# Second x into the residual buffers, more identity products, pool weights asked for later, w_in asked for earlier, in a trunk-layer kernel on 8 cores

## The chip, the cores and the metric

The kernel runs on the 8 cores of one Trainium2 chip. Each core computes one of the 8 batch entries with the same program and shares nothing with the others but the chip's memory. The metric is the device time in microseconds of the slowest core; lower is better. Each core has TensorE (PE) for matmuls, VectorE (DVE), ScalarE (ACT), GpSimd (POOL), SyncE (SP) and 16 DMA engines, which serve the transfers that SP, ACT and POOL ask for.

## The reference

One layer with x of 4096 x 1024 per core, in float32:

```python
h = rmsnorm(x, pre_w)
proj = h @ w_in                                  # 1024 x 2816
xc, bg, cg, gc, xp, gp, q, ga = split(proj)      # 4 x 384, 2 x 384, 2 x 256
y_conv = bg * short_conv_causal(cg * xc, conv_w)             # width 3
y_pool = multiscale_pool(xp, pool_w, pool_scale)  # windows 2, 4, 8, 16; a 96 x 96 linear per group, then a scale
y_att = memory_attention(q, rmsnorm(mem, mem_norm_w), w_kv)  # 4 heads, 256 memory rows
y = concat([y_conv * silu(gc), y_pool * silu(gp), y_att * silu(ga)]) @ w_out
return x + rmsnorm(y, post_w)
```

## The kernel before

The 4096 rows are worked through in 8 chunks of 512 rows, and a chunk in 4 tiles of 128 rows. Every engine has its own program, written out by hand; semaphores tie them together. TensorE's order is a list of stages (`stages`), of which these come first:

- `first_transposes` (lines 305 and 310): for each of the 4 tiles of chunk 0, 8 transposes of the scaled x (`hb`) once the tile is there, followed by a number of products of the identity with itself. These write to a PSUM bank that nobody reads; how many there are stands in the list `WARM`.
- `first_blocks` (lines 341 and 318): 7 output blocks of the input projection of chunk 0 (`FIRST`: gp, q and ga) are built side by side in 7 banks, so that each of the 8 row blocks of `w_in`'s first column slab (896 columns, "slab 0") is used as soon as it has landed. A row block gives 7 matmuls. In front of the matmuls of row blocks 6 and 7 stand 8 transposes each of chunk 1, behind them 16 more. These read all four `hb` tiles of chunk 1.
- `inproj` (line 357) comes next, with the same 7 blocks for chunk 1, then the transposes of slab 1's pool columns (line 368) and the fold (line 380), which multiplies the pool weights into `w_in`. From the first instruction of line 357 on, nearly everything on TensorE is `inproj` and the output projection (line 462).

ScalarE takes the sum of squares of each x tile (line 528), then a logarithm and an exponential for the norm's factor. VectorE scales the tile into `hb` (line 803), and, after the transposes, copies them from PSUM into `xT` (line 810). Later it multiplies `pool_w` by `pool_scale` into `pws` (line 823), which the fold needs.

The transfers are asked for in this order. SP: x of chunk 0 into `xin0` to `xin3`; x of chunk 1 into the same four buffers, each when `hb` of the tile before is done; `pool_w` and `pool_scale` into parts of `xr2` and `xr3`; `mem` into `xr0` and `xr1`, once row block 3 of slab 1 is there; then x of chunk 2 and the residual x. `xr` are the residual buffers, which get the x of chunk 0 as residual only after `mem` and the memory keys are done with them. POOL asks for all weights, with a conversion to bf16 on the way: it waits for tile 1 of the first x, then sends slab 0 (8 requests, line 1038), slab 1 (8), `w_kv`, slab 2 (8) and `w_out`. In the profile SP's transfers are queue q1 and POOL's are q0.

Of the kernel before, what the change touches and what calls it, by code (L numbers as in the profile page):

```python
# [13 lines left out]
KB = 8  # L14
# [11 lines left out]
SLABS = [(1920, DIN), (1152, 1920), (0, 1152)]  # L26


WARM = [12, 6, 6, 6]
FIRST = ["gp0", "gp1", "gp2", "q0", "q1", "ga0", "ga1"]  # L30


# [111 lines left out]
def build_nc(S):  # L144
# [4 lines left out]
    x_d = nc.dram_tensor("x", [S, D], F32, kind="ExternalInput").ap()  # L149
# [13 lines left out]
    with st:  # L163
        def sb(name, shape, dt):
            return st.enter_context(nc.sbuf_tensor(name, shape, dt))

        def sem(name):
            return st.enter_context(nc.semaphore(name))
# [22 lines left out]
        xin = [sb("xin%d" % i, [128, D], F32) for i in range(4)]  # L191
        xr = [sb("xr%d" % i, [128, D], F32) for i in range(4)]
        hb = [sb("hb%d" % i, [128, D], BF16) for i in range(4)]
        xT = [sb("xT%d" % i, [128, KB, T], BF16) for i in range(2)]
        YT = [sb("YT%d" % i, [128, KB, T], BF16) for i in range(2)]
        junk = sb("junk", [128, D], BF16)
        ss_in = sb("ss_in", [128, 4], F32)
        ln_in = sb("ln_in", [128, 4], F32)
        rstd_in = sb("rstd_in", [128, 4], F32)
# [36 lines left out]
        s_read = [sem("bank%d_read" % b) for b in range(8)]  # L236

        s_x = [sem("x_loaded%d" % i) for i in range(4)]
        s_xr = [sem("xres_loaded%d" % i) for i in range(4)]
        s_win = [[sem("win_%d_%d" % (n, kb)) for kb in range(KB)] for n in range(3)]  # L240
        s_mem = [sem("mem_loaded%d" % i) for i in range(2)]
# [20 lines left out]
        s_hb = sem("hb_done")  # L262
# [246 lines left out]
        def _(e):  # L509
# [15 lines left out]
            def sumsq(src, out, acc):  # L525
                if nsq[0]:
                    e.wait_ge(s_sq, nsq[0])
                e.activation(out=out, in_=src, func=AF.Square, accum_out=acc).then_inc(s_sq)  # L528
                nsq[0] += 1
# [6 lines left out]
                e.activation(out=rsb[:, i0:i1], in_=lnb[:, i0:i1], func=AF.Exp, scale=-0.5).then_inc(s_rs)  # L536

            def input_sumsq(c, i):
                e.wait_ge(s_x[i], 16 * (c + 1))
                sumsq(xin[i][:], junk[:], ss_in[:, i:i + 1])  # L540

            def input_rstd(c):
                e.wait_ge(s_hb, 4 * c)
# [138 lines left out]
            for mb in range(2):  # L682
                b = filled(("v", mb))
                e.activation(out=v_sb[:, mb, :].rearrange("p (q m) -> p q m", q=2),
                             in_=ps[:, b, 0:256].rearrange("p (m q) -> p q m", q=2), func=AF.Copy).then_inc(s_read[b])
# [12 lines left out]
            for i in range(4):  # L698
                input_sumsq(2, i)
# [53 lines left out]
        def _(e):  # L753
# [43 lines left out]
            def input_scale(c, i):  # L797
                e.wait_ge(s_rsin, 4 * c + i + 1 if c < 2 else 7 + c)
                if c in (1, 2) and i == 0:
                    filled(("t", c - 1, 3))  # L800
                elif c > 2:
                    e.wait_ge(s_turned[i], 16 * (c - 2))
                e.tensor_scalar(out=hb[i][:], in0=xin[i][:], scalar1=rstd_in[:, i:i + 1], scalar2=None,  # L803
                                op0=ALU.mult).then_inc(s_hb)

            def transposed(c, pr):
# [219 lines left out]
        def _(e):  # L1026
# [3 lines left out]
            for j in range(3):  # L1030
                e.memset(XP[j][:, 0:16], 0.0).then_inc(s_histp)
                e.memset(U[j][:, 0:2], 0.0).then_inc(s_histu)
            e.wait_ge(s_x[1], 16)
            for n, (a, z) in enumerate(SLABS):
                if n == 2:
                    e.dma_start(out=E[:], in_=wkv_d.rearrange("(kb p) c -> p kb c", p=128)).then_inc(s_wkv, 16)
# [16 lines left out]
        def _(e):  # L1053
            def rows(d, t):
                return d[t * 128:(t + 1) * 128, :]
# [5 lines left out]
            def load_x(c):  # L1061
                for i in range(4):
                    if c > 0:
                        e.wait_ge(s_hb, 4 * (c - 1) + i + 1)
                    e.dma_start(out=xin[i][:], in_=rows(x_d, 4 * c + i)).then_inc(s_x[i], 16)

            def turn(c):
                filled(("in", "bg2", c - 2))
                for i in range(4):
                    e.wait_ge(s_hb, 4 * c + i + 1)  # L1070
                    e.dma_start_transpose(out=xT[c % 2][:, :, i * 128:(i + 1) * 128], in_=hb[i][:]).then_inc(s_turned[i], 16)
# [17 lines left out]
                e.dma_start(out=rows(out_d, t), in_=res[i][:]).then_inc(s_st[i], 16)  # L1089

            load_x(0)
            load_x(1)
            e.dma_start(out=poolw_f, in_=poolw_d.rearrange("g c d -> c g d")).then_inc(s_poolw, 16)
            e.dma_start(out=xr[3][0:96, 0:384], in_=pscale_d.partition_broadcast(96)).then_inc(s_poolw, 16)
            e.wait_ge(s_win[1][3], 16)
# [60 lines left out]
```

## Time and profile before

| what | us |
|---|---|
| median of 3 runs | 477.75 (477.74 to 478.18) |
| the profiled execution | 478.86 |
| its span on the slowest core, 3 | 477.3 |
| spans of the 8 cores | 473.4 to 477.3 |
| TensorE busy on core 3 | 456.7 (96%) |
| VectorE busy | 332.7 (70%) |
| ScalarE busy | 259.3 (54%) |

The span runs from the first to the last instruction of a core. The profiled execution's time is 1.54 us longer than the span of its slowest core. Times in the rows below count from the start of the span of the core that is named. A row block of slab 0 is 128 x 896; a tile of x is 128 x 1024 float32, 512 KB. The granted clock is a share of TensorE's 2.4 GHz.

### The profile page before, as it was taken

Reading aid. Unit: us, or ns where it says so; the run is one execution under the profiler, and the core shown is the slowest. Engines: PE = TensorE matmul, PEld = TensorE weight load, DVE = VectorE, ACT = ScalarE, POOL = GpSimd, SP = SyncE. Lnnn points to the kernel's source line nnn. Section 1 sums busy time; section 2 is a strip of 40 time slices with the busy share of each in tenths; the row PEclk is TensorE's granted clock in tenths of the full one; section 3 lists DMA queues with packets and bytes.
Section 4 is the critical chain, followed back from the end, with each engine's and each line's share of the span. In section 5 each row is a group of like instructions: output and inputs, shape, how many; then the busy total and the mean of one; then the engine's idle time right before and its main releaser. Section 6 shows DMA issues by size and latency. Waiting matters only on the chain.

```text
span 477.3 us, 8214 instructions; the slowest of 8 cores (473.4 to 477.3 us)
## 1 busy us (share of the span) xinstructions
PE 456.7 (96%) x2383; PEld 208.8 (44%) x2383; DVE 332.7 (70%) x501; ACT 259.3 (54%) x513; POOL 33.6 (7%) x84
## 2 busy tenths in 40 slices
PE   2779999999999999999999999999999999999995
PEld 2434645444444444444444444444444444444442
DVE  3522288898898288864998568973998558852887
ACT  4445596674744565456653756446744734436343
POOL 3910001010000000000001000000001000000000
PEclk9889999999999999999999999999999999999999
DMA  6999999738218831991239511791138121521124
GB/s 188 225 166 208 175 154 240 255 38 210 111 44 145 285 147 44 173 301 57 89 86 229 197 63 44 153 314 65 44 101 200 56 88 45 145 77 45 45 83 183
DMA packets 44989, 65.86 MB, mean 138 GB/s; under 512 B 27801, under 2 KB 30994, under 8 KB 44946
## 3 DMA queue, kind: packets, MB, share of 16 engines
q1 hardware_dynamic: 39680, 56.40, 40.0%
q0 software_dynamic: 5216, 8.91, 12.6%
q8 instruction: 21, 0.34, 0.3%
q14 instruction: 22, 0.18, 0.1%
q10 hardware_dynamic: 50, 0.01, 0.0%
HBM read 51.16 MB, written 16.78 MB: 142 GB/s over the span
## 4 chain that ended last, share of the span: by engine, by line
PE 92%; DMA 5%; POOL 0%; issue 0%; DVE 0%; DVEq 0%; ACT 0%; SPq 0%; ACTq 0%; POOLq 0%
PE ps_all L357 61%; PE ps_all L462 22%; DMA w_in_sb<-w_in 4%; PE ps_all L424 2%; PE ps_all L341 2%; PE ps_all L445 1%; DMA xin<-x 1%; PE ps_all L434 1%; PE ps_all L471 1%; POOL w_in_sb L1038 0%; PE ps_all L380 0%; PE ps_all L368 0%; PE ps_all L412 0%; PE ps_all L404 0%; DVE xT L810 0%
## 5 line engine op out<-in xcount | busy, mean ns | idle before, releaser
L357 PE MATMUL ps_all<-xT,w_in_sb 128*128 128x512 bf16 x1352 | 299.2, 379 | 0.2 <-DVE xT L810 0.2
L357 PEld LDWEIGHTS ps_all<-xT,w_in_sb 128*128 128x128 bf16 x1352 | 130.9, 98 | 162.5 <-issue 11.1
L462 PE MATMUL ps_all<-w_out_sb,YT 128*128 128x512 bf16 x496 | 111.5, 379 | 0.0
L918 DVE SCALAR_TENSOR_TENSOR tpost<-ps_all,rstd_y,postw_bc 128x1024 f32<-128x1024 f32 x28 | 35.9, 1281 | 59.5 <-ACT rstd_y L536 59.4
L462 PEld LDWEIGHTS ps_all<-w_out_sb,YT 128*128 128x128 bf16 x496 | 48.6, 98 | 58.5 <-issue 0.2
L528 ACT ACTIVATE junk<-ps_all 128x1024 bf16<-128x1024 f32 (+1 forms) x33 | 32.8, 994 | 59.7 <-PE ps_all L462 59.1
L923 DVE TENSOR_TENSOR xr<-tpost,xr 128x1024 f32<-128x1024 f32 x28 | 34.3, 1225 | 9.9 <-DVE tpost L918 5.0
L857 DVE SCALAR_TENSOR_TENSOR sB<-sA,wcol 128x525 f32<-128x525 f32 (+1 forms) x48 | 36.5, 760 | 5.0
L528 ACT ACTIVATE junk<-xin 128x1024 bf16<-128x1024 f32 x32 | 33.7, 1054 | 11.3 <-DMA xin<-x 10.0
L523 ACT ACTIVATE E<-ps_all 128x512 bf16<-128x512 f32 x64 | 33.1, 615 | 10.0 <-PE ps_all L424 10.0
L803 DVE TENSOR_SCALAR hb<-xin,rstd_in 128x1024 bf16<-128x1024 f32 x32 | 22.8, 760 | 14.9 <-ACT rstd_in L536 14.9
L601 ACT ACTIVATE ta<-U,pcol 128x512 f32<-128x512 f32 x24 | 16.4, 713 | 26.4 <-DVE U L876 26.4
L523 ACT ACTIVATE sgc<-ps_all 128x512 f32<-128x512 f32 x24 | 14.2, 596 | 22.7 <-PE ps_all L357 22.6
L523 ACT ACTIVATE sgp<-ps_all 128x512 bf16<-128x512 f32 x24 | 14.0, 593 | 20.5 <-PE ps_all L357 14.8
L523 ACT ACTIVATE XP<-ps_all 128x512 f32<-128x512 f32 x24 | 14.4, 600 | 15.8 <-PE ps_all L357 15.6
L1046 POOL COPY XP<-XP 128x16 f32<-128x16 f32 x21 | 11.5, 549 | 154.5 <-DVE YT L871 154.5
L871 DVE TENSOR_TENSOR YT<-sA,sgp 128x512 bf16<-128x512 f32 x24 | 16.6, 692 | 6.8 <-DVE sA L862 4.6
L853 DVE TENSOR_TENSOR sA<-XP 128x527 f32<-128x527 f32 x24 | 16.9, 705 | 5.4 <-ACT XP L523 4.0
L897 DVE TENSOR_TENSOR YT<-ta,sgc 128x512 bf16<-128x512 f32 x24 | 16.6, 692 | 5.6 <-DVE ta L893 5.1
L857 DVE SCALAR_TENSOR_TENSOR sA<-sB,wcol 128x521 f32<-128x521 f32 x24 | 18.3, 761 | 2.5
L862 DVE SCALAR_TENSOR_TENSOR sA<-sB,wcol,XP 128x512 f32<-128x512 f32 x24 | 18.0, 751 | 2.5
L341 PE MATMUL ps_all<-xT,w_in_sb 128*128 128x512 bf16 x56 | 15.8, 438 | 3.7 <-DMA w_in_sb<-w_in 3.7
(97 smaller groups left out, 338.7 us busy)
## 6 DMA issues: line engine op xcount, KB each, us to landing
xin<-x SPq DMA_DIRECT2D x32, 512.0 KB, 9.1
xr<-x SPq DMA_DIRECT2D x28, 512.0 KB, 12.2
out<-xr SPq DMA_DIRECT2D x28, 512.0 KB, 2.7
w_in_sb<-w_in POOLq DMA_DIRECT2D x8, 288.0 KB, 40.4
w_in_sb<-w_in POOLq DMA_DIRECT2D x8, 224.0 KB, 15.4
w_in_sb<-w_in POOLq DMA_DIRECT2D x8, 192.0 KB, 24.6
out<-xin SPq DMA_DIRECT2D x3, 512.0 KB, 2.6
E<-w_kv POOLq DMA_DIRECT2D x1, 1024.0 KB, 35.7
```

The lines of the kernel that those rows point to most:

```text
L341: ins = e.matmul(ps[:, b, :], lhsT=weights(name, kb), rhs=xT[0][:, kb, :], start=(kb == 0), stop=(kb == KB - 1))
L357: ins = e.matmul(ps[:, b, :], lhsT=weights(name, kb), rhs=xT[c % 2][:, kb, :], start=(kb == 0), stop=(kb == KB - 1))
L462: ins = e.matmul(ps[:, b + half, :], lhsT=YT[c % 2][:, kb, i * 128:(i + 1) * 128], rhs=w_out_sb[:, kb, half * 512:(half + 1) * 512], start ...
L523: e.activation(out=out, in_=ps[:, b, :], func=func, scale=scale).then_inc(s_read[b])
L528: e.activation(out=out, in_=src, func=AF.Square, accum_out=acc).then_inc(s_sq)
L803: e.tensor_scalar(out=hb[i][:], in0=xin[i][:], scalar1=rstd_in[:, i:i + 1], scalar2=None, op0=ALU.mult).then_inc(s_hb)
L853: linked(e.tensor_tensor(out=sA[:, 1:W], in0=xp[:, 1:W], in1=xp[:, 0:W - 1], op=ALU.add))
L857: linked(e.scalar_tensor_tensor(out=dst[:, 2 * lvl - 1:W], in0=src[:, lvl - 1:W - lvl], scalar=wcol[:, k:k + 1], in1=src[:, 2 * lvl - 1:W] ...
L862: linked(e.scalar_tensor_tensor(out=dst[:, 16:W], in0=src[:, 16:W], scalar=wcol[:, 1:2], in1=xp[:, 16:W], op0=ALU.mult, op1=ALU.subtract))
L871: e.tensor_tensor(out=YT[c % 2][:, 3 + j, :], in0=dst[:, 16:W], in1=sgp[c % 2][j][:], op=ALU.mult).then_inc(s_ytp)
L918: e.scalar_tensor_tensor(out=tpost[:].rearrange("p (a f) -> p a f", a=2), in0=ps[:, b:b + 2, :], scalar=rstd_y[:, i:i + 1], in1=postw_bc[: ...
L923: e.tensor_tensor(out=xr[i][:], in0=tpost[:], in1=xr[i][:], op=ALU.add).then_inc(s_res)
```

## The change

Four edits. `WARM`, the number of identity products behind each of the 4 tiles, goes from 12, 6, 6, 6 to 12, 12, 12, 24. The x of chunk 1 is loaded into `xr0` to `xr3`, with semaphores of its own and with no wait, directly behind the first x; ScalarE's sum of squares and VectorE's scaling of chunk 1 read it there. The requests for `pool_w` and `pool_scale`, whose buffers lie in `xr2` and `xr3`, wait until row block 6 of slab 0 has landed and all 8 `hb` tiles are done. POOL's first request for `w_in` waits for tile 0 of x in place of tile 1.

```diff
-WARM = [12, 6, 6, 6]
+WARM = [12, 12, 12, 24]
...
+        s_xb = [sem("x_second_loaded%d" % i) for i in range(4)]
...
             def input_sumsq(c, i):
-                e.wait_ge(s_x[i], 16 * (c + 1))
-                sumsq(xin[i][:], junk[:], ss_in[:, i:i + 1])
+                if c == 1:
+                    e.wait_ge(s_xb[i], 16)
+                    sumsq(xr[i][:], junk[:], ss_in[:, i:i + 1])
+                else:
+                    e.wait_ge(s_x[i], 16 * max(c, 1))
+                    sumsq(xin[i][:], junk[:], ss_in[:, i:i + 1])
...
-                e.tensor_scalar(out=hb[i][:], in0=xin[i][:], scalar1=rstd_in[:, i:i + 1], scalar2=None,
+                src = xr if c == 1 else xin
+                e.tensor_scalar(out=hb[i][:], in0=src[i][:], scalar1=rstd_in[:, i:i + 1], scalar2=None,
                                 op0=ALU.mult).then_inc(s_hb)
...
-            e.wait_ge(s_x[1], 16)
+            e.wait_ge(s_x[0], 16)
...
+            def load_second_x():
+                for i in range(4):
+                    e.dma_start(out=xr[i][:], in_=rows(x_d, 4 + i)).then_inc(s_xb[i], 16)
...
             load_x(0)
-            load_x(1)
+            load_second_x()
+            e.wait_ge(s_win[0][KB - 2], 16)
+            e.wait_ge(s_hb, 8)
             e.dma_start(out=poolw_f, in_=poolw_d.rearrange("g c d -> c g d")).then_inc(s_poolw, 16)
             e.dma_start(out=xr[3][0:96, 0:384], in_=pscale_d.partition_broadcast(96)).then_inc(s_poolw, 16)
```

SP's queue at the start of the program, before (`hb_done` counts scaled tiles, `win_n_k` is row block k of slab n):

```order
1 L1065 DMA xin<-x 128x1024 x4
2 L1065 DMA xin<-x 128x1024 [waits hb_done] x4
3 L1093 DMA xr<-pool_w 96x4x96
4 L1094 DMA xr<-pool_scale 96x384
5 L1097 DMA xr<-mem 128x1024 [waits win_1_3]
6 L1097 DMA xr<-mem 128x1024
```

and after:

```order
1 L1071 DMA xin<-x 128x1024 x4
2 L1075 DMA xr<-x 128x1024 x4
3 L1105 DMA xr<-pool_w 96x4x96 [waits win_0_6,hb_done]
4 L1106 DMA xr<-pool_scale 96x384
5 L1109 DMA xr<-mem 128x1024 [waits win_1_3]
6 L1109 DMA xr<-mem 128x1024
```

The order is the same; the wait has moved from the second x to the pool weights, and with them the loads of `mem` stand behind it.

TensorE's first instructions, before (the transposes of a tile of `hb`, and the identity products behind them):

```order
2 L305 MATMUL ps_all<-ident_b,hb 128x128 x8
3 L310 MATMUL ps_all<-ident_b 128x128 x12
4 L305 MATMUL ps_all<-ident_b,hb 128x128 x8
5 L310 MATMUL ps_all<-ident_b 128x128 x6
6 L305 MATMUL ps_all<-ident_b,hb 128x128 x8
7 L310 MATMUL ps_all<-ident_b 128x128 x6
8 L305 MATMUL ps_all<-ident_b,hb 128x128 x8
9 L310 MATMUL ps_all<-ident_b 128x128 x6
10 L341 MATMUL ps_all<-xT,w_in_sb 128x512 x42
```

and after:

```order
2 L306 MATMUL ps_all<-ident_b,hb 128x128 x8
3 L311 MATMUL ps_all<-ident_b 128x128 x12
4 L306 MATMUL ps_all<-ident_b,hb 128x128 x8
5 L311 MATMUL ps_all<-ident_b 128x128 x12
6 L306 MATMUL ps_all<-ident_b,hb 128x128 x8
7 L311 MATMUL ps_all<-ident_b 128x128 x12
8 L306 MATMUL ps_all<-ident_b,hb 128x128 x8
9 L311 MATMUL ps_all<-ident_b 128x128 x24
10 L342 MATMUL ps_all<-xT,w_in_sb 128x512 x42
```

30 identity products have come in, 18 of them between the last transposes and the first matmul of the projection.

## Rows read from the trace of the kernel before

**Rows 1.** The cores: span and mean granted TensorE clock.

```profile
core 3: 477.3 us, clock 0.992
core 4: 473.4 us, clock 0.999
core 5: 476.9 us, clock 0.999
```

**Rows 2.** Timeline, PE, core 3: start, length, instruction, idle before it.

```profile
28.52 4.87 PE L341 MATMUL ps_all<-xT,w_in_sb 128*128 128x512 bf16 x14 [2.29 <-DMA w_in_sb<-w_in]
...
38.04 1.46 PE L357 MATMUL ps_all<-xT,w_in_sb 128*128 128x512 bf16 x6
```

**Rows 3.** Timeline, PE, core 4.

```profile
34.09 1.46 PE L357 MATMUL ps_all<-xT,w_in_sb 128*128 128x512 bf16 x6
```

**Rows 4.** Timeline, PE, core 5.

```profile
17.59 1.67 PE L341 MATMUL ps_all<-xT,w_in_sb 128*128 128x512 bf16 x7 [1.09 <-DMA w_in_sb<-w_in]
...
28.14 3.18 PE L341 MATMUL ps_all<-xT,w_in_sb 128*128 128x512 bf16 x14 [1.12 <-DMA w_in_sb<-w_in]
...
36.71 1.06 PE L318 MATMUL ps_all<-ident_b,hb 128*128 128x128 bf16 x16
37.61 1.46 PE L357 MATMUL ps_all<-xT,w_in_sb 128*128 128x512 bf16 x6
...
53.54 2.25 PE L380 MATMUL ps_all<-pws,YT 96*128 96x96 bf16 x32
```

**Rows 5.** Chain of waits, core 5, 0 to 42 us: start, length, what.

```profile
9.10 3.92 POOL w_in_sb L1038 x7
13.02 21.39 DMA w_in_sb<-w_in
...
35.37 1.51 PE ps_all L341 x7
```

**Rows 6.** Requests of row blocks 5 and 6, core 5: sent when, time to landing.

```profile
L1038 POOL DMA_DIRECT2D w_in_sb<-w_in x2: 548/553/558, 12.0 to 12.5; - x2
...
DMA to landing us min/median/max: 16.9/17.7/18.5
```

**Rows 7.** Stretches, core 5; last three numbers: clock, DMA share, GB/s.

```profile
10.00:12.00 2.00, 2.00 (x22) 2.00 (x20) 0.80 (x1) 1.40 (x4) 2.00 (x5) 1.00 0.78 211
```

**Rows 8.** Stretches, core 3.

```profile
10.00:12.00 2.00, 2.00 (x22) 2.00 (x20) 0.79 (x1) 1.11 (x3) 2.00 (x5) 1.00 0.47 164
...
30.00:32.00 2.00, 2.00 (x6) 0.67 (x5) 0.00 (x0) 0.38 (x2) 0.00 (x0) 0.50 1.04 131
```

**Rows 9.** Timeline, ACT, core 5: first tile, last tile of the second x.

```profile
6.12 1.06 ACT L528 ACTIVATE junk<-xin 128x1024 bf16<-128x1024 f32 x1 [2.14 <-DMA xin<-x]
...
27.48 1.06 ACT L528 ACTIVATE junk<-xin 128x1024 bf16<-128x1024 f32 x1 [0.60 <-DMA xin<-x]
```

**Rows 10.** Requests under way from 10 to 12 us, core 5.

```profile
w_in_sb<-w_in POOLq DMA_DIRECT2D x5, 224.0 KB, 14.4
```

**Rows 11.** DMA queues, core 5, 16 to 24 us: packets, MB, share of 16 engines.

```profile
q0 software_dynamic: 372, 0.59, 53.1%
q1 hardware_dynamic: 324, 1.20, 46.7%
```

**Rows 12.** DMA queues, core 5, 27 to 34 us.

```profile
q1 hardware_dynamic: 393, 0.24, 22.4%
```

**Rows 13.** Request of `pool_scale`, core 5: sent when, time to landing.

```profile
L1094 SPq DMA_DIRECT2D xr<-pool_scale x1: 641/641/641, 16.8 to 16.8; - x1
...
DMA to landing us min/median/max: 20.0/20.0/20.0
```

**Rows 14.** Timeline, DVE, core 5: last `hb` of chunk 1, first copy after `pws`.

```profile
29.42 0.75 DVE L803 TENSOR_SCALAR hb<-xin,rstd_in 128x1024 bf16<-128x1024 f32 x1 [1.68 <-ACT rstd_in L536]
...
50.75 0.69 DVE L828 COPY YT<-ps_all 96x1024 bf16<-96x1024 bf16 x1 [11.19 <-PE ps_all L368]
```

**Rows 15.** DMA queues, core 5, 2 to 10 us.

```profile
q1 hardware_dynamic: 505, 1.87, 85.1%
```

## The prediction

> **What bounds the kernel now.** I read the cores first. The spans go from 473.4 to 477.3 us, and core 3 is the slowest and has the lowest granted clock of the three shown, 0.992 [rows 1]. Next the matmul order of three cores, to find the first matmul of line 357, with which the dense part of the program begins. It starts at 38.04 us on core 3, at 34.09 on core 4 and at 37.61 on core 5 [rows 2 to 4]. Taken from the spans, 439.3 us are left on each of the three, to a tenth. So all that tells one core from another happens before line 357, and from there on TensorE sets a fixed length. The question about this change is then one of the first 38 us: when does line 357 start on the slowest core, and does the part behind it stay at 439.3?
>
> What ends last ahead of line 357: the chain of core 5 goes through one transfer of `w_in`, from 13.02 for 21.39 us, and then through 8 transposes, 7 matmuls and 8 transposes [rows 5]. That is row block 7 of slab 0, which landed at 13.02 + 21.39 = 34.4; block 6 landed at 12.5 + 18.5 = 31.0 and block 5 at 12.0 + 16.9 = 28.9 [rows 6]. Line 357 starts 37.61 - 34.4 = 3.2 us after block 7: 0.44 for 8 transposes, 1.51 for 7 matmuls, 0.90 for 16 transposes, the rest semaphores [rows 4, 5]. The transfers themselves have little room: on core 5 the 16 DMA engines are busy to 78% from 10 to 12 us, and this is the only hole of the stretch [rows 7]. So the start is bound by the work of the DMA engines, and the change can win what it takes out of their way up to block 7 and no more, unless TensorE becomes the bound.
>
> I use core 5 for the sum. Core 3 lost time by its clock: for 14 matmuls of line 341 it took 4.87 us where core 5 took 3.18, 1.7 more [rows 2, 4]. The granted clock was 0.50 of 2.4 GHz there, so the lower level of 1.2, from 30 to 32 us, after TensorE had stood idle for 2.29 us [rows 2, 8].
>
> **The second x, and `w_in` asked for earlier.** Both move requests to an earlier place and add no bytes. On core 5 POOL sends the first request at 9.10, when tile 1 of x is in [rows 5]; tile 0 was in by 6.12, when ScalarE took it [rows 9]. With the same 0.6 us behind the landing POOL would start at 6.7, 2.4 earlier. The queue of `w_in` moves nothing yet from 10 to 12 us, with five requests under way in that window [rows 10]; I estimate 3 us from the first request to the first packet, so packets from about 10.0. The four tiles of the second x are issued back to back behind the first four; before, each waits for `hb`. What that gives is the hole in which the DMA engines had too little to do: (1 - 0.78) x 2 us = 0.44 on core 5, (1 - 0.47) x 2 = 1.06 on core 3 [rows 7, 8]. Beyond that an earlier request only changes the order of the same work: from 16 to 24 us the two queues get 372 and 324 packets, nearly halves [rows 11]. The two requests for which no row shows the new place, x and `w_in` both waiting from 10 us on, are thus costed at 0.44 (1.06 on core 3).
>
> **The pool weights later.** `pool_w` and `pool_scale` are asked for at about 16 us and move from 27 us on, in front of block 7. Their queue took 22.4% of 7 us = 1.57 us of the 16 engines from 27 to 34 us [rows 12]. After the change they are issued when block 6 is in and `hb` counts 8, so this leaves block 7's way: -1.57. It may be more: block 7 comes 3.4 us after block 6, block 6 only 2.1 after block 5 [rows 6]. If the 1.3 us too many are pool packets in one slow engine, they go as well. The bounds of this term are -1.57 and -1.57 - 1.3 = -2.87; I take half of the 1.3, -2.2, since the pool load is what was in flight just then but a slow engine would be slow without it.
>
> What hides their new place: SP now waits at about 29 us, with only the loads of `mem` behind it, and these wait for block 3 of slab 1 anyway (they went out at 40.96 us). VectorE forms `pws` at 39.0 and then waits 11.19 us, until 50.75 [rows 14]. From the end of the second x (27.4) to the end of `pool_scale` (16.8 + 20.0 = 36.8) it was 9.4 us, so from 29 they should land by 38.4 [rows 9, 13]. The fold would need them at 53.54 - 2.7 = 50.8 [rows 4]. Even the full 20.0 us from issue to landing end at 49.7, with half a microsecond for `pws` and two copies of 0.69 behind it, 51.6: 0.8 us on the path at worst, nothing by my value.
>
> **The identity products.** 30 more: 6 after tile 1, 6 after tile 2, 18 after tile 3. One takes 0.90/16 = 56 ns at 2.4 GHz (the 16 transposes from 36.71 on, same shape), and twice that, 112, at 1.2 [rows 4]. The 6 after each of tiles 1 and 2 take 0.34 to 0.67 us, in waits for the next `hb` (1.19 and 0.77 us on core 3): nothing. The 18 more behind tile 3 push the first matmul of `w_in`. On core 5 it was free to start at 17.59 - 1.09 = 16.5 [rows 4]; 18 x 56 ns = 1.0 give 17.5, at the lower clock 24 x 112 in place of 6 x 56, 18.9. Tile 3 of x may be 0.7 later too, as it now shares the engines for its last half tile. So TensorE starts at 18.2 to 19.6 in place of 17.59, and then needs 8 x 1.51 = 12.1 for matmuls and 0.45 + 0.45 + 0.90 for transposes: line 357 at 32.1 to 33.5. That is below what block 7 allows (next paragraph), so the cover is the wait for `w_in`; gone, they cost 0.6 to 2.0.
>
> On the clock the rows say: core 4, with the products of before, stayed at 0.999 [rows 1], core 3 did not. The Trainium skill (TensorE: Matmul & The Clock Gate, Part 1: The HAM clock gate) says that the slow clock is the default and that activity releases it; by that rule the added products spare core 3 its 1.7 us. The sum without it stands, since it goes by core 5, which had no such loss.
>
> **The second x as the last to land.** After tile 3 of the second x lands (27.4), ScalarE and VectorE need until 29.42 + 0.75 = 30.2 for `hb` [rows 9, 14], 2.8 us; then come 0.45 + 1.51 + 0.45 + 1.51 + 0.90 = 4.8 on TensorE. So line 357 is never before that landing + 7.6. By 10 us 505 packets of x are through [rows 15], 647 of 8 x 144 are left, and at 324 per 8 us they end at 26.0, or with the 0.6 us of a landing 26.6: line 357 at 34.2.
>
> **The sum.** Block 7 at 34.4 - 0.44 - 2.2 = 31.7, line 357 at 34.9, in place of 37.6: -2.7. Second x: 34.2. TensorE: 32.1 to 33.5. Block 7 is last, with 0.7 us to the next. All later transfers of POOL's queue move with it. The profiled execution took 478.86, 1.54 over its span; core 5 after: 476.9 - 2.7 + 1.54 = 475.7. The median of the runs, 477.75, lies 1.11 below the profiled one, 0.4 of which is core 3 over core 5; less the other 0.7 that makes **475.0**. Bounds of the main case: -0.44 - 1.57 = -2.0 (475.7) and -0.44 - 2.87 = -3.3, with core 3's 1.06 for 0.44 -3.9 (473.8).
>
> **Rivals.**
> - TensorE is the bound. If slow engines were slow because of the pool loads, block 7 lands under 29.5 and line 357 starts at 32.1 to 33.5: with 32.6, 5.0 less than before, 472.7. For: block 7's late 1.3 us. Against: the totals of the DMA engines don't shrink by that much.
> - The clock. A stretch at 1.2 GHz inside the first matmuls, with block 7 or the second x just in: 1.7 us back, as core 3 shows [rows 2]; -1.0, 476.7. Against: core 4, and the added products.
> - No change. Pool packets filled gaps that nothing else would have filled; only the hole of 0.44 comes back: 477.3. For: the same bytes must come in, and the rates of eight cores may hang on one another.
> - Slower. `w_in`, in the engines 2.4 us sooner, takes the larger part, and tile 3 of the second x lands last. It decides from a landing of 37.6 - 7.6 = 30.0 on and is slower by over 0.2% from 31.0; that needs 647 packets at 32 per us in place of 40. At 31.5 it is 479.2. Against: x held 324 of 696 packets [rows 11].
>
> **How the numbers follow.** Main case (473.8 to 476.1) 0.50, TensorE bound 0.17, clock 0.16, no change 0.12, slower 0.05. A measurement of this kernel can tell about 0.2%, 0.96 us, from no change. Faster: 0.50 + 0.17 + 0.16 = 0.83; within: 0.12; slower: 0.05. The range takes in the main case, the clock, the centre of the TensorE case and half of "no change": 472.7 to 477.2.
>
> **What would show it.** Right: POOL's first request near 6.7; no share under 0.9 from 10 to 12 us; line 357 near 35 on the slowest core, ended by `w_in`; 439.3 us behind it; no wait of the fold. Wrong: the chain ahead of line 357 through `hb` (second x last), matmuls of line 341 without waits (TensorE bound), a clock near 0.5 between 20 and 35 us, block 7 still 3.4 us behind block 6 (then pool loads were not the cause), or more than 439.3 behind line 357, which none of my terms has.

## The result, and the profile after

The changed kernel takes **476.76 us**, the median of its six runs (the fastest 476.33), where the kernel before took 478.03 beside it: a ratio of **0.9964, 95% interval 0.9948 to 0.9981**. In one of the six (568.58) four cores ran in the slow state, at a granted clock of 0.82; the medians of this document take in such runs and the ratios, intervals and means over cores do not, and the median of the other five is 476.56. The kernel is thus 1.7 us faster by the ratio and 1.5 by the median without that run, where the forecast was 2.7 and 475.0. The time lies in the stated range, and "faster by over 0.2%" came true. But it lies above the main case (473.8 to 476.1), and the ratio of the forecast, 475.0/477.75 = 0.9942, is outside the interval. Some 0.6 of the expected gain is there.

The profiled execution took 476.96, 1.56 over its span of 475.4. Here are cores 3 to 7, against [rows 1]:

```profile
core 3: 474.0 us, clock 0.998
core 4: 473.7 us, clock 0.999
core 5: 473.8 us, clock 0.998
core 6: 475.3 us, clock 0.995
core 7: 475.4 us, clock 0.996
```

Cores 3 and 5 gave back 3.3 and 3.1 us. Core 4 got 0.3 us slower. Core 7 is the slowest, with core 6 a tenth behind it. The matmul order of core 5 (start, length, instruction, idle before it and what ended it) answers to [rows 4]:

```profile
16.34 1.67 PE L342 MATMUL ps_all<-xT,w_in_sb 128*128 128x512 bf16 x7
19.37 1.67 PE L342 MATMUL ps_all<-xT,w_in_sb 128*128 128x512 bf16 x7 [1.35 <-DMA w_in_sb<-w_in]
...
23.20 6.43 PE L342 MATMUL ps_all<-xT,w_in_sb 128*128 128x512 bf16 x28 [2.16 <-DMA w_in_sb<-w_in]
29.48 0.61 PE L319 MATMUL ps_all<-ident_b,hb 128*128 128x128 bf16 x8
...
34.28 1.46 PE L358 MATMUL ps_all<-xT,w_in_sb 128*128 128x512 bf16 x6
```

Line 341 of before is 342 now, 357 is 358, 318 is 319. Line 358 starts at 34.28 where 357 started at 37.61, and 473.8 - 34.3 = 439.5 us are left behind it. Two waits of over 0.5 us for a landing are left on the way, ahead of blocks 1 and 2. From 23.20 on TensorE works without one. The chain of waits says the same, against [rows 5]:

```profile
5.91 1.18 POOL w_in_sb L1044 x2
7.08 15.88 DMA w_in_sb<-w_in
...
23.20 1.67 PE ps_all L342 x7
...
24.95 4.69 PE ps_all L342 x21
```

The transfer in it is no longer the last block but the third, which lands at 7.08 + 15.88 = 22.96. Line 358 is 11.3 us behind that landing: 6 blocks of 1.51, 32 transposes, a few tenths of waits. On cores 0, 2 and 3 the chain goes through block 3 in the same way. Block 7 of core 5 was asked for at 9.83 and landed 20.2 later, at 30.1. With the 3.2 us behind it, it would have allowed 33.3:

```profile
L1044 POOL DMA_DIRECT2D w_in_sb<-w_in x1: 688/688/688, 9.8 to 9.8; - x1
...
DMA to landing us min/median/max: 20.2/20.2/20.2
```

The same two rows for block 2, first after and then before:

```profile
L1044 POOL DMA_DIRECT2D w_in_sb<-w_in x1: 558/558/558, 7.1 to 7.1; - x1
...
DMA to landing us min/median/max: 15.9/15.9/15.9
```

```profile
L1038 POOL DMA_DIRECT2D w_in_sb<-w_in x1: 558/558/558, 10.3 to 10.3; - x1
...
DMA to landing us min/median/max: 11.8/11.8/11.8
```

It was asked for 3.2 us earlier and landed 0.9 later, at 23.0 in place of 22.1. The second x is in the engines beside it from 10 us on; with that held back, block 2 lands at 16.4 to 18.1 (experiment 3). Over all cores, in us from the span's start:

| | before | after |
|---|---|---|
| block 2 of slab 0 lands | 19.8 to 22.1 | 21.9 to 23.1 |
| block 7 of slab 0 lands | 30.9 to 34.4 | 30.1 to 31.3 |
| last tile of the second x lands | 25.2 to 27.5 | 23.8 to 24.8 |
| first matmul of line 357/358 | 34.1 to 38.0, mean 36.2 | 34.1 to 35.8, mean 34.7 |

Cores 6 and 7 end last for another reason. Core 7, matmul order:

```profile
17.24 1.67 PE L342 MATMUL ps_all<-xT,w_in_sb 128*128 128x512 bf16 x7 [0.56 <-DMA w_in_sb<-w_in]
...
23.29 7.89 PE L342 MATMUL ps_all<-xT,w_in_sb 128*128 128x512 bf16 x28 [2.14 <-DMA w_in_sb<-w_in]
...
35.82 1.46 PE L358 MATMUL ps_all<-xT,w_in_sb 128*128 128x512 bf16 x6
```

28 matmuls took 7.89 us there and 6.43 on core 5. The stretches tell why (the last three numbers are granted clock, DMA share, GB/s), core 5 first, then core 7:

```profile
10.00:12.00 2.00, 2.00 (x21) 1.82 (x20) 1.09 (x2) 1.81 (x5) 2.00 (x4) 1.00 0.84 240
24.00:27.00 3.00, 2.93 (x15) 1.23 (x13) 1.27 (x2) 2.46 (x6) 0.00 (x0) 1.00 1.05 172
```

```profile
24.00:27.00 3.00, 3.00 (x9) 1.04 (x8) 1.38 (x2) 2.52 (x5) 1.29 (x2) 0.50 1.08 165
```

The clock was 0.50, the lower level of 1.2 GHz, after an idle time of 2.14 us ahead of block 2. That is 7.89 - 6.43 = 1.5 us, and it is what separates core 7 from core 5. The first row also shows the hole of [rows 7] only partly filled: 0.84 in place of 0.78. The queues of core 5 from 10 to 12 us, when `w_in` had moved nothing in the kernel before, from 16 to 24 us, against [rows 11], and from 27 to 34, against [rows 12] (packets, MB, share of 16 engines):

```profile
q0 software_dynamic: 26, 0.05, 21.8%
...
q0 software_dynamic: 497, 0.79, 66.7%
q1 hardware_dynamic: 251, 0.89, 34.7%
...
q0 software_dynamic: 801, 1.12, 106.0%
q1 hardware_dynamic: 102, 0.04, 3.7%
```

From 16 to 24 us `w_in` now takes two packets for one of x, and the pool loads are nearly out of the stretch before block 7: 3.7% where they held 22.4%. Their new place costs nothing. `pool_scale` ends the wait of `pws` at 41.32, about 3 us later than I had it, and VectorE still waits until 47.42 for the transposes of slab 1's pool columns (line 369 now), against [rows 14]:

```profile
41.32 0.55 DVE L829 TENSOR_TENSOR pws<-xr 96x384 bf16<-96x384 f32 x1 [5.55 <-DMA xr<-pool_scale]
47.42 0.69 DVE L834 COPY YT<-ps_all 96x1024 bf16<-96x1024 bf16 x1 [5.55 <-PE ps_all L369]
```

### The profile page after: what moved, and what is told of

The parts are those of the page before. It is cut to its first block, busy times and chain, and to the rows that moved or that the text cites. A ratio compares the mean times of both kernels' runs of the same rounds, so it can differ in the third digit from the quotient of the medians.

```text
span 475.4 us, 8272 instructions; the slowest of 8 cores (473.4 to 475.4 us)
## 1 busy us (share of the span) xinstructions
PE 456.9 (96%) x2413; PEld 210.4 (44%) x2413; DVE 332.6 (70%) x501; ACT 259.3 (55%) x513; POOL 34.8 (7%) x84
## 4 chain that ended last, share of the span: by engine, by line
PE 93%; DMA 4%; issue 0%; DVE 0%; DVEq 0%; ACT 0%; POOL 0%; ACTq 0%; POOLq 0%
PE ps_all L358 62%; PE ps_all L463 23%; DMA w_in_sb<-w_in 3%; PE ps_all L342 2%; PE ps_all L425 2%; PE ps_all L446 1%; DMA xin<-x 1%; PE ps_all L435 1%; PE ps_all L472 1%; PE ps_all L381 0%; PE ps_all L369 0%; PE ps_all L405 0%; PE ps_all L413 0%; DVE xT L816 0%; PE ps_all L319 0%
## 5 line engine op out<-in xcount | busy, mean ns | idle before, releaser
L358 PE MATMUL ps_all<-xT,w_in_sb 128*128 128x512 bf16 x1352 | 299.2, 379 | 0.2 <-DVE xT L816 0.2
L529 ACT ACTIVATE junk<-ps_all 128x1024 bf16<-128x1024 f32 (+1 forms) x33 | 32.8, 993 | 59.8 <-PE ps_all L463 59.1
L929 DVE TENSOR_TENSOR xr<-tpost,xr 128x1024 f32<-128x1024 f32 x28 | 34.3, 1225 | 7.4 <-DVE tpost L924 5.0
L529 ACT ACTIVATE junk<-xin 128x1024 bf16<-128x1024 f32 x28 | 29.5, 1054 | 3.7 <-DMA xin<-x 2.4
L606 ACT ACTIVATE ta<-U,pcol 128x512 f32<-128x512 f32 x24 | 16.4, 713 | 26.4 <-DVE U L882 26.4
L524 ACT ACTIVATE sgp<-ps_all 128x512 bf16<-128x512 f32 x24 | 14.0, 592 | 21.1 <-PE ps_all L358 14.8
L809 DVE TENSOR_SCALAR hb<-xin,rstd_in 128x1024 bf16<-128x1024 f32 x28 | 19.5, 751 | 6.7 <-ACT rstd_in L537 6.7
L1055 POOL COPY U<-U 128x2 f32<-128x2 f32 x21 | 4.3, 203 | 210.7 <-DVE YT L903 210.7
## 6 DMA issues: line engine op xcount, KB each, us to landing
E<-w_kv POOLq DMA_DIRECT2D x1, 1024.0 KB, 36.2
```

The costliest lines, as they stand in the source:

```text
L358: ins = e.matmul(ps[:, b, :], lhsT=weights(name, kb), rhs=xT[c % 2][:, kb, :], start=(kb == 0), stop=(kb == KB - 1))
L524: e.activation(out=out, in_=ps[:, b, :], func=func, scale=scale).then_inc(s_read[b])
L809: e.tensor_scalar(out=hb[i][:], in0=src[i][:], scalar1=rstd_in[:, i:i + 1], scalar2=None, op0=ALU.mult).then_inc(s_hb)
L929: e.tensor_tensor(out=xr[i][:], in0=tpost[:], in1=xr[i][:], op=ALU.add).then_inc(s_res)
```

## The experiments

Twelve kernels ran in four groups (1 to 4, 5 to 8, 9 to 11, 12), each beside the kernel before on its chip. Its medians there were 478.5, 478.8, 478.7 and 478.7, so kernels are compared by their ratios to it. In each, 439.3 to 440.1 us lay behind the first matmul of `inproj` (line 357, or 358, 363 or 364 by the lines added) on every core. What differs stands ahead of it, in the landings and the clock.

**1. The pool weights where they were, nothing else undone.** They are asked for at 5.5 us, since SP no longer waits for `hb` ahead of them, and not at 16 as before, and they go to two other buffers (`R[0]`, `R[1]`), as `xr` holds the second x.

```diff
-            e.wait_ge(s_win[0][KB - 2], 16)
-            e.wait_ge(s_hb, 8)
             e.dma_start(out=..., in_=pool_w ...)      # into R[0]
             e.dma_start(out=..., in_=pool_scale ...)  # into R[1]
+            e.wait_ge(s_hb, 8)
```

> The changed kernel with the pool weights asked for at their old place (directly behind the second x), in two buffers that are free then (R0, R1). Theory A (the start is now set by row block 2 of slab 0: line 358 starts 11.1 us behind its landing, and the pool loads only touched the late blocks): block 7 lands about 1.6 to 3 us later than in the changed kernel (30.1 to 31.3 there), near 33; where it passes 31.1 it ends the chain, so line 358 starts near 36, median core span near 475.5 against 473.8. Theory B (the pool loads never were in the way, the late block 7 of the kernel before came from a slow engine): block 7 stays near 31, nothing changes, 473.8.

479.64 us, ratio 1.0024 (1.0004 to 1.0043): 0.6% over the changed kernel, and slower than before. The chain of core 6, here through block 6, and of core 2, through block 7, then the matmul order of core 6:

```profile
9.67 21.64 DMA w_in_sb<-w_in
...
10.21 23.47 DMA w_in_sb<-w_in
```

```profile
31.76 0.61 PE L319 MATMUL ps_all<-ident_b,hb 128*128 128x128 bf16 x8 [1.94 <-DMA w_in_sb<-w_in]
...
36.57 1.46 PE L358 MATMUL ps_all<-xT,w_in_sb 128*128 128x512 bf16 x6
```

Over the cores, blocks 3 to 5 land nearly as in the changed kernel, block 6 at 29.8 to 32.8 (28.5 to 29.6 there) and block 7 at 32.3 to 33.8 (30.1 to 31.3). That is 2.5 us later in the mean of the eight. Block 6 is what ends last on five cores and block 7 on two, where the expectation had block 7. The pool weights' own share of the engines was 1.57 us [rows 12]; they cost more than that, inside the bounds of the prediction. Cores 1, 3 and 7 also lost clock, so not all of the 0.6% is the landing.

**2. `w_in` asked for when the second tile of x is in, as before.**

```diff
-            e.wait_ge(s_x[0], 16)
+            e.wait_ge(s_x[1], 16)
```

> The changed kernel with POOL waiting for tile 1 of x again. Theory A (block 2 sets the start): every block is asked for 1.5 to 2.4 us later while the second x is already in the engines, so block 2 lands 1.5 us or more later than 22.7, and line 358 starts near 36: median core span 475.3 against 473.8. Theory B (only the total of the engines' work counts, as in the prediction's term of 0.44 for the hole): no change beyond 0.5 us.

477.93, ratio 0.9986 (0.9972 to 1.0000), some 1 us worse than the changed kernel, with intervals that overlap a little. On core 0:

```profile
17.96 1.46 PE L342 MATMUL ps_all<-xT,w_in_sb 128*128 128x512 bf16 x6 [2.19 <-DMA w_in_sb<-w_in]
22.61 9.40 PE L342 MATMUL ps_all<-xT,w_in_sb 128*128 128x512 bf16 x35 [3.19 <-DMA w_in_sb<-w_in]
...
36.65 1.46 PE L358 MATMUL ps_all<-xT,w_in_sb 128*128 128x512 bf16 x6
```

Block 1 lands only at 21.2 to 23.2, 3.0 us later in the mean than in the changed kernel. Block 2 lands at 22.8 to 24.4, 0.8 later and not the 1.5 of the expectation, and block 7 at 29.9 to 31.2 as there. Four cores (0, 2, 4, 6) fell to 1.2 GHz, and line 358 started there at 36.1 to 37.4. On the four others it started at 34.4 to 35.5. So in the changed kernel the earlier request is worth something through the first blocks and the clock, and nothing through block 7, by which I had costed it.

**3. The second x held back**: SP waits for tile 2 of the first x. I expected this to be faster, or 0.5 us slower.

```diff
+            e.wait_ge(s_x[2], 16)
             load_second_x()
```

> The changed kernel with the second x asked for when tile 2 of the first x is in, about 7 us later than now. Theory A (the second x shares the engines with blocks 0 to 2 and so makes block 2 late; the second x itself has about 2.5 us to spare): block 2 lands about 1 us earlier, the last tile of the second x about 1 us later (25.2), line 358 starts 0.5 to 1 us earlier: median core span 473.1 against 473.8. Theory B (the total counts): block 7 and the second x land later by the hole that comes back, 0.5 us, the span is the same or 0.5 longer.

481.05, ratio **1.0044** (1.0020 to 1.0069). Requests, tiles and matmuls of core 0 (SP, ScalarE, TensorE):

```profile
9.21 2.67 SPq L1075 DMA_DIRECT2D xr<-x  x4
```

```profile
18.77 1.06 ACT L529 ACTIVATE junk<-xr 128x1024 bf16<-128x1024 f32 x1 [5.90 <-DMA xr<-x]
...
28.60 1.06 ACT L529 ACTIVATE junk<-xr 128x1024 bf16<-128x1024 f32 x1 [1.54 <-DMA xr<-x]
```

```profile
31.43 0.61 PE L319 MATMUL ps_all<-ident_b,hb 128*128 128x128 bf16 x8 [2.79 <-DVE hb L809]
...
36.24 1.46 PE L358 MATMUL ps_all<-xT,w_in_sb 128*128 128x512 bf16 x6
```

Neither theory came true. Block 2 landed 5.6 us earlier in the mean of the cores, and not 1; the last tile of the second x landed 4.5 later, and not 1, and so it became the bound, as in the rival "slower". On core 0 it landed at 28.46 and line 358 started at 36.24, **7.8 us** behind it; the prediction had 7.6. The wait is for `hb` now, not for `w_in`. Five cores lost clock in it as well; core 1 waited 6.43 us for `hb` and started line 358 at 40.3. The mechanism of the rival is thus real, with its price. It decides earlier than I had put it, though. With line 358 at 34.3 the second x is last from a landing of 34.3 - 7.8 = 26.5 on, and from 36.2 - 7.8 = 28.4 on the start is no earlier than the mean of before; I had worked out 30.0 from core 5's late 37.6. In the changed kernel it lands at 23.8 to 24.8.

**4. Products with the identity in the waits for blocks 1 to 3.**

```diff
+FILL = [12, 24, 8, 0, 0, 0, 0, 0]
...
+                    if FILL[kb]:
+                        read_out(("t", 0, 3))
+                        spare = PL[("t", 1, 0)][0]
+                        for _ in range(FILL[kb]):
+                            e.matmul(ps[:, spare, 0:128], lhsT=ident_b[:], rhs=ident_b[:], start=True, stop=True)
```

> The changed kernel with 12, 24 and 8 more identity products behind the matmuls of row blocks 0, 1 and 2, in the waits for the next block. Theory A (the two slowest cores, 475.3 and 475.4, lost 1.4 us to the lower clock after waits of 2.1 to 2.3 us in front of block 2): no core falls to 1.2 GHz between 16 and 35 us, the slowest core comes near 474.2, the median span stays at 473.8. Theory B (the clock falls on its own, whatever is done in the waits): one or two cores still at 475.3. If the products cost time, the median goes up by up to 0.5.

476.20, ratio 0.9952 (0.9934 to 0.9970). On core 5:

```profile
20.57 1.50 PE L351 MATMUL ps_all<-ident_b 128*128 128x128 bf16 x24
22.29 1.67 PE L343 MATMUL ps_all<-xT,w_in_sb 128*128 128x512 bf16 x7 [0.22 <-DMA w_in_sb<-w_in]
...
33.67 1.46 PE L364 MATMUL ps_all<-xT,w_in_sb 128*128 128x512 bf16 x6
```

No core was at 1.2 GHz from 17.2 us to the first matmul of `inproj` (line 364 here), which started at 33.7 to 35.0, and the spans were 473.0 to 474.3. The same holds for the profiles of kernels 8 and 11, which have such products too: in the waits for `w_in` none of 24 cores fell, where 2 of 8 had after, and 4 of 8 in 2. One profile of the changed kernel (10) has no fall either, but over all runs, profiled or not, a core's mean granted clock was 0.995 or less in 4 of 192 cases in 4, 8 and 11, and in 16 of 104 in the changed kernel. So it is likely that products inside the waits prevent most of the falls; the groups ran on different chips. The Trainium skill (TensorE: Matmul & The Clock Gate, Part 1: The HAM clock gate) says that activity releases the slow clock. These counts agree with that. The interval overlaps that of the changed kernel, so a gain over it is likely and not shown.

**5. The second x in its old buffers, each tile behind its `hb`.**

```diff
-            load_second_x()
+            load_x(1)
```

> The changed kernel with the second x loaded as before, through the xin buffers, each tile when hb of the tile ahead is done; the other three edits stay. Theory A (a request of SP that is sent when the packets of w_in are already moving comes in late, as in the run with the second x held, where its first tile landed 8 us after the request; line 358 starts no sooner than 7.7 us behind the last tile): w_in blocks 1 to 3 land 2 to 3 us earlier than in the changed kernel, the last tile of the second x at 27 to 28.5 in place of 24.1, line 358 near 35.5, median core span 475.0 against 473.8. Theory B (only the total counts and the new buffers bring just the hole of 0.44 us): 474.2.

478.93, ratio 0.9991 (0.9970 to 1.0012). The chain of core 0, and its last tile:

```profile
14.84 13.06 DMA xin<-x
...
29.98 0.76 DVE hb L805
```

```profile
28.04 1.06 ACT L529 ACTIVATE junk<-xin 128x1024 bf16<-128x1024 f32 x1 [0.53 <-DMA xin<-x]
```

The last tile lands at 26.2 to 28.6 and on all cores but core 3 line 358 starts 7.8 behind it: 27.9 and 35.7 here. Blocks 1 to 3 come early (15.0 to 22.4). The landings are those of theory A, but the median core span was 474.3 where it had 475.0; the time is set by core 3 (477.4), which also lost clock. This is the other side of win_undone: whichever of the two streams is asked for later is the one that ends last.

**6. The pool weights alone**, in the kernel before.

```diff
+            e.wait_ge(s_win[0][KB - 2], 16)
+            e.wait_ge(s_hb, 8)
             e.dma_start(out=..., in_=pool_w ...)
```

> The kernel before with the one edit that SP waits for block 6 of slab 0 and for 8 hb tiles ahead of the pool weights. Theory A (the pool loads were in block 7's way, by 2.7 us as the run with them at their old place shows): block 7 lands near 31 in place of 33, line 357 then starts 7.7 us behind the last tile of the second x (26.7), near 34.6, in place of 36.6: median core span 474.1 against 475.9, so this edit alone gives four fifths of the change. Theory B (it takes all the edits together): 475.5 or more.

477.02, ratio **0.9959** (0.9939 to 0.9980): as much as the whole change. On core 7:

```profile
29.06 0.61 PE L318 MATMUL ps_all<-ident_b,hb 128*128 128x128 bf16 x8 [0.42 <-DVE hb L803]
...
33.87 1.46 PE L357 MATMUL ps_all<-xT,w_in_sb 128*128 128x512 bf16 x6
```

Block 7 lands at 29.0 to 32.3, 2.3 us earlier in the mean than in the kernel before, and line 357 starts at 33.4 to 36.2. On core 7 and two others the last tile of the second x ends last (it landed at 26.1 there), on the other five it is block 4: again not block 7.

**7. `w_in` alone**, in the kernel before.

```diff
-            e.wait_ge(s_x[1], 16)
+            e.wait_ge(s_x[0], 16)
```

> The kernel before with the one edit that POOL waits for tile 0 of x in place of tile 1. Theory A (block 7 is bound by the total of the engines, pool loads among it): blocks 0 to 3 land 1 to 2 us earlier, block 7 at 32.5 to 33, line 357 near 36.2, median core span 475.5 against 475.9, no more than 0.5 gained. It can be worse by the second x, whose requests then come when w_in is already moving: last tile at 28, 7.7 behind it 35.7, still below block 7's 36.2. Theory B (asking earlier moves every block by 2 us): 474.

477.44, ratio 0.9981 (0.9963 to 0.9998). Block 7 lands at 30.0 to 32.4 and the second x at 25.7 to 28.2. Block 7 is thus 1.7 us earlier in the mean than in the kernel before, which the expectation did not have: with the pool loads still in the way, the earlier request does move block 7. The chain goes through block 7 on core 4 and through x on core 7:

```profile
10.39 22.00 DMA w_in_sb<-w_in
```

```profile
15.24 12.99 DMA xin<-x
```

That is a gain of 0.9 us, with an interval that ends just short of 1. It doesn't add to that of the pool weights: 5 holds both of them and the identity products, and is not faster than 6 alone.

**8. Fill, and the second x in two halves**, tiles 2 and 3 behind the landing of tile 0.

```diff
+                    if i == 2:
+                        e.wait_ge(s_xb[0], 16)
```

> The run with the added products in the waits (fill), and tiles 2 and 3 of the second x asked for when tile 0 of it is in (14.5). Theory A: the gap in SP's queue lets blocks 2 to 4 land 0.5 to 1 us earlier, the last tile of the second x lands near 25.7 (7.7 behind it: 33.4), line 358 starts at 33.6 in place of 34.3: median core span 473.2 against 473.75. Against it: the last tile comes at 27 or later, as with requests that are sent into a busy queue; then 474.5 or more.

476.53, ratio 0.9945 (0.9926 to 0.9963). Blocks 1 and 2 come earlier (block 2 at 18.8 to 20.9), but the last tile of x moves to 26.2 to 27.0 and on six cores ends last, 7.8 us ahead of the first matmul of `inproj` (33.9 to 35.0 over the eight). On core 0 the chain reads:

```profile
14.62 11.54 DMA xr<-x
```

By its ratio it can't be told from fill, and `inproj` starts no earlier.

**9. The old identity products**, with the rest of the change.

```diff
-WARM = [12, 12, 12, 24]
+WARM = [12, 6, 6, 6]
```

> The changed kernel with 12, 6, 6, 6 identity products again. Theory A (the start is set by row blocks 2 to 4 and TensorE behind them; the products end before row block 0 lands or within 0.3 us of it, and the clock falls in the waits ahead of block 2, which they don't touch): line 358 near 34.3 where the clock holds, median core span 473.8, one or more cores at 1.2 GHz for a stretch as in the changed kernel. Theory B (the added products keep the clock up): more cores lose 1.4 us, median 474.5 or more, slowest over 476.5.

475.18, ratio 0.9947 (0.9929 to 0.9964). The median core span is 473.1, where A had 473.8 and B more. Line 358 starts at 33.4 to 34.3. One core fell to 1.2 GHz, core 1 from 14.8 to 18.2 us, and it lost nothing by it, as it then had to wait 1.84 us for block 2 anyway.

**10. The changed kernel again**, in the same group.

> The changed kernel itself once more, on the chip of the two runs above, to compare them with it: median core span 473.8, slowest 474.8 to 475.4 by whether a core's clock falls ahead of block 2; ratio to the kernel before 0.996.

476.40, ratio 0.9965 (0.9949 to 0.9981), the same as at first. No core fell in this profile. The interval overlaps that of 9. But the mean over the eight cores' spans, a finer measure than the slowest core, was 473.65 us here (473.2 to 473.9 in eight runs) and 473.16 in 9 (473.0 to 473.4 in five), on the same chip. So the added products seem to cost some 0.5 us; where, the two profiles don't show, as line 358 starts only 0.1 earlier in 9 in the mean. That they bring something, no run shows.

**11. The pool weights alone, with the added products and fill**, and x and `w_in` as before.

```diff
-WARM = [12, 6, 6, 6]
+WARM = [12, 12, 12, 24]
+FILL = [0, 24, 24, 8, 0, 0, 0, 0]
```

> The kernel before with the pool weights later, the new list of identity products, and 24, 24 and 8 more products behind the matmuls of row blocks 1, 2 and 3; the second x and the request for w_in as before. Theory A (the pool edit is what the change gains, the fall of the clock is the rest): no core at 1.2 GHz between 20 and 35 us, median core span 474.0, slowest 475.5, as long as the changed kernel to 0.5 us. Theory B (second x and w_in bring their own part in the changed kernel): 1 us or more slower than the changed kernel of the same call.

477.21, ratio 0.9978 (0.9965 to 0.9991), 0.6 us behind the changed kernel by the ratios and 0.5 by the mean over the cores' spans (474.13). No core lost clock in the profile, and `inproj` starts at 33.5 to 36.2, with block 7 up to 32.1 and the second x up to 28.1. This speaks for a small part of the gain from the two earlier requests, since the clock can't be the reason; the intervals overlap.

**12. Fill with the old identity products**, the version that seemed best; against 4:

```diff
-WARM = [12, 12, 12, 24]
+WARM = [12, 6, 6, 6]
```

> The changed kernel with the old 12, 6, 6, 6 behind the transposes, and 12, 24 and 8 identity products behind row blocks 0, 1 and 2 in the waits. Theory A (the old list costs nothing and the clock can only fall in the waits for blocks 1 and 2): no core at 1.2 GHz from 20 us on, all cores within 1 us of one another, slowest core 474.0 or less, ratio to the kernel before 0.994 to 0.995. Theory B (the long list is needed to get the clock up ahead of block 0): one or two cores at 1.2 GHz between 14 and 20 us, with at most 0.3 us to pay, since block 2 is last anyway.

476.69, ratio 0.9957 (0.9942 to 0.9972): no better than the others, and neither theory came true. Core 2 was the slowest, at 475.9, where A had 474.0 or less and B at most 0.3 us to pay. Its first block landed at 18.1:

```profile
18.60 2.60 PE L343 MATMUL ps_all<-xT,w_in_sb 128*128 128x512 bf16 x6 [2.45 <-DMA w_in_sb<-w_in]
```

```profile
20.00:22.00 2.00, 2.00 (x13) 1.31 (x12) 0.75 (x1) 1.58 (x4) 2.00 (x4) 0.50 1.06 250
```

With the shorter list ahead of block 0 that wait grows to 2.45 us, and the clock falls there. So the long list may have a use where block 0 is late, and 9 had no such core. Over its runs a core's mean clock was 0.995 or less in 5 of 48 cases, more often than with the long list (4 of 192). By the ratios no version is shown to beat the changed kernel.

The mean over the eight cores' spans, against that of the kernel before on the same chip (474.6 to 475.5):

| kernel | us |
|---|---|
| 3, second x held | +2.6 |
| 1, pool weights as before | +1.3 |
| 5, second x as before | -0.1 |
| 7, `w_in` alone | -0.3 |
| 2, `w_in` as before | -0.3 |
| 11, pool weights with products | -0.5 |
| 6, pool weights alone | -0.7 |
| 8, second x in halves | -0.7 |
| 10, the changed kernel | -1.0 |
| 12, fill, old list | -1.2 |
| 4, fill | -1.2 |
| 9, old list | -1.5 |

On one chip this mean scatters by some 0.3 us from run to run, and each row is the difference of two means of 5 to 28 runs.

## Why the prediction was right, and where it was wrong

**The place was right.** All of the gain lies ahead of line 357. Behind it lie 439.3 to 439.8 us, where the kernel before had 439.3 to 440.3. The 439.3 of the prediction was read from three cores; cores 6 and 7 of before had 440.3 and 440.0, so not quite all that tells cores apart happens ahead of that line. POOL's first request came at 5.2 to 6.9 over the cores, and on core 5, for which I had worked out 6.7, at 5.9. It did not bring the packets forward by as much: `w_in` begins to move there at 10.5 and not at 12.6, 4.6 us behind the request and not the 3 of my estimate (3.5 in the kernel before).

**The pool weights were right**, as the term that carries the gain. I took 2.2 out of 1.57 to 2.87. The landing of block 7 is 2.5 us later with them in its way (1), and their move alone gives the whole ratio (6), and 0.7 of the 1.0 us by the mean over the cores' spans. Their new place is hidden as said, though they landed at 41.2 and not at 38.4; the cover reaches to 47.

**The step that failed is "Block 7 is last, with 0.7 us to the next".** Block 7 wasn't last: it landed at 30.1 on core 5, 1.6 earlier than in my sum, and would have allowed 33.3. Block 2 was, with a start of line 358 at 34.3. I had a bound for TensorE, 32.1 to 33.5, worked out from the *first* matmul of `w_in` as if TensorE then never waited again. The rows of before already showed a wait of 1.12 us for a block at 28.14 [rows 4], and I left those waits out because they fitted into the wait for block 7. With block 7 early they don't. That the bound missed by only 0.8 us is luck, as two errors in it offset each other: the matmuls of `w_in` began at 16.3 on core 5 and not at 18.2 to 19.6, and the two waits of 1.35 and 2.16 us were not in it. The right bound is the latest of (landing of block k + what TensorE still has to do behind it): block 2 at 23.0 + 11.3 = 34.3 on core 5, block 7 at 30.1 + 3.2 = 33.3, the second x at 24.4 + 7.8 = 32.2. So the gain on core 5 was 3.3, from its 37.6, more than my 2.7, and cut off by block 2; without that it would have been 4.3.

**"Beyond that an earlier request only changes the order of the same work" was right and not followed to its end.** I took the order as indifferent. It was not: the second x is in the engines from 10 us on and came to its end at 24.4, where I had 26.6; block 2 came 0.9 later although it was asked for 3.2 earlier. I had also taken halves for both streams from [rows 11]; they were 497 and 251 packets.

**The clock was one term short.** I gave it 0.16 as a rival, for a stretch at 1.2 GHz with block 7 or the second x just in. The falls of cores 6 and 7 came ahead of block 2, after 2.3 and 2.1 us of idle time, and the added products stand in the waits for `hb`, ahead of block 0. There 1.5 us were lost, about the 1.7 of core 3 [rows 2], on the two cores which then set the time. So the measured time came about as in this rival (476.7) and not as in the main case, but with block 2 in the place of block 7. The sum went by core 5 because it had no such loss; but the time is that of the slowest core, and with eight cores one of them pays it often.

**"Less the other 0.7" was mis-sized too.** I took the profiled 478.86 for longer than usual, since the three runs shown had a median of 477.75. The kernel before then ran at 478.03 and, on four chips, at 478.5 to 478.8, so the profiled execution was 0.1 to 0.8 longer than usual, and the sum should have stopped nearer to 475.7.

The ledger, from the forecast to the measured time: 475.0; -0.4 since core 5 came in at 473.8 and not at 474.2; +1.6 since cores 6 and 7 stand above it, by the clock; +0.5 since the profiled execution lies 0.2 over the median and not 0.7. That makes 476.7, and 476.76 was measured (against the 476.56 of five runs the last term is +0.3).

**Two slips** on which nothing hangs. A pool load that is sent at 29 and takes the full 20.0 us lands at 49.0, and not at 49.7. And the main case reaches to 475.7 by its bounds, where the chances give it up to 476.1.

**The rivals.** "The clock" came nearest. "TensorE is the bound" has the rest of it, with another time: TensorE works without a pause behind block 2, but it starts line 358 at 34.3 and not at 32.6, since it waits for that block. "Slower" exists (3), nearer than I had put it and still not reached. "No change" fell. The second x's price of 7.6 was right to 0.2 in three kernels (3, 5, 8: 7.8). Of my signs of being right, a share of 0.9 from 10 to 12 us did not come (0.84); of those of being wrong, a clock near 0.5 between 20 and 35 us did. Block 7 came 1.5 us behind block 6 on core 5, where it had been 3.4, which speaks for the pool loads as the cause.

**What stays open:** where the longer list of identity products costs time, and whether it brings anything; and how much the earlier requests bring at all beside the pool weights. Undone one at a time in the changed kernel (2, 5) each costs 1.0 to 1.3 us, which says that they need each other; against the pool weights alone (6, 0.9959) the whole change (0.9964 and 0.9965) shows no gain, while 11 stands 0.6 behind it. By the ratios of 6 and 10 the requests may cost 1.5 us or gain 1. The mean over the cores says 0.3 to 0.5 us of gain (6 and 11 against 10).

## What to carry to other kernels

Where a start is bound by a stream of transfers, list for each block its landing plus the work that is left behind it, and not only the last: taking something out of the last one's way moves the bound to an early one, and from then on only the order of requests counts. A small load that isn't needed yet can cost the stream more than its own share of the engines, as it did here, and putting it behind the stream may be worth all that a larger rearrangement is. Products that are to keep the clock up belong in the very wait after which it falls; ahead of it they did not prevent the fall on cores 6 and 7.

## What the runs showed of the hardware

- **A late request into busy engines.** In x_held2 SP asked for the second x at 9.2 us on core 0, with one tile of the first x and POOL's requests under way, and the first tile landed at 18.6, 9.4 later; blocks 0 to 2 of `w_in` landed at 12.6, 14.1 and 16.4 meanwhile. After the first tile the others came at 3.8, 2.7 and 3.4 us. In the changed kernel, where SP asks at 3.0 on core 5, tile 0 of the second x lands at 13.8, 2.8 after the last of the first x. That a stream which comes second into busy engines is held back so long in its first tile I had not expected, and why it is was not separated.
- **Shares of two queues.** By the Trainium skill (DMA: Bandwidth & Descriptors, Queues, rings and completion order) an engine goes round its queues packet by packet. The 372 and 324 packets of before are nearly equal, as that would give for two queues that always have work [rows 11]; the 497 and 251 of after are not. Whether x's queue had work for every engine all the time, and whether a packet of the profile is one of that rule, no run here shows.
- **Small loads in a stream's way.** The pool loads hold 22.4% of 7 us, 1.57 us [rows 12], and their place moves block 7 by 2.5 us (1) or 2.3 (6).
- **The first packet of POOL's queue.** It comes 3.2 to 3.8 us behind the first request over the eight cores before, and 4.3 to 5.5 behind it in the changed kernel, where the queue of x has more at hand.
- **The clock is not certain.** After single waits of 2.0 to 2.5 us it fell on some cores (core 6 in pool_only after 1.97, cores 6 and 7 after, core 2 in last) and not on others: core 5 kept 1.00 behind its 2.16, and core 2 in x_held2 stayed at it behind 2.84.
